# Attention's raw exponentials, turned by a product with a diagonal of row reciprocals

## The chip, the core and the metric

The kernel runs as one program on one core of a Trainium2 chip. The metric is the device time of one execution, in microseconds (us). The core has five engines that run their own queues in order and wait for each other on semaphores: TensorE (PE in the profile; PEld is its weight load), VectorE (DVE), ScalarE (ACT), GpSimd (POOL) and SyncE (SP), which here only issues DMAs.

## The reference, cut to what matters

The model has two blocks, each of two layers, over 512 tokens of width 1024. Three of its attentions go through the function that is changed: one per layer of the first block (8 heads, keys chosen by an index) and one in the second block (16 heads, a band of chunks with a relative bias). What is computed in each of them for a head of 64 columns:

```python
s = einsum('bqhd,bkhd->bhqk', q, k) * scale + bias     # bias: -inf where a key is hidden
p = softmax(s, axis=-1)                                # exp(s - max) / row sum
o = einsum('bhqk,bkhd->bqhd', p, v)
```

## The kernel before, in words

`softmax_attention` is one stage of the program. Stages run one after the other; within a stage each engine has its own instruction list, written out by hand, and the order of the calls in the file is the order of its queue. The stage runs three times: `sparse_attention` twice (8 heads each) and `band_attention` once (16 heads).

The work is cut into items. An item n is a head h and a tile t of 128 queries, four items a head, and item t sees the first (t + 1) x 128 keys, so its width is 128, 256, 384 or 512. An item goes through these steps:

- PE, `scores` (L1256, L1257, L1260): three products in split precision, high by high, high by low and low by high. The third product of a head's first item waits for the lower half of that head's queries (L1259).
- DVE, `mask` (L1342): bias, mask and the row's extreme, from PSUM to SBUF.
- ACT, `exponentials` (L1401): the exponential into one of five tiles `p(n)`, with the row sum beside it.
- DVE, `row_sum` (L1347): the reciprocal of the row sum, into column 3 of the item.
- POOL (L1317): the exponentials of the item, times the reciprocal of their row, in place.
- PE, `turn` (L1268): t + 1 transposes of 128x128 blocks into PSUM, in one of four banks. The identity is the moving operand, the block of `p(n)` the stationary one.
- ACT, `probs_hi` (L1409), and DVE, `probs_lo` (L1354): the upper and the lower part of the turned weights, back to SBUF.
- PE, `head` (L1280): twelve products of values and turned weights per head, in two groups of six; DVE's `copy_head` (L1359) takes the result out.

The engines run these steps shifted against each other: at step n PE issues the scores of item n + 1, the turn of item n - 4 and, twice a head, half of the head products; DVE the mask of n, the reciprocal of n - 1, the lower part of n - 6 and, once a head, the copy; ACT the upper part of n - 5 and the exponential of n.

POOL's queue holds more than the multiply: the lower halves of the values, after each of the first four items (L1300), of the keys, once per two heads after the third item (L1304), and of the queries of the head after next, after a head's fourth item (L1310). ACT makes the upper halves (L1425, L1388, L1393). `K.scr_q` is a buffer of 128x512 that this stage does not use.

Of the kernel before, what the change touches and what calls it, by code (L numbers as in the profile page):

```python
# [14 lines left out]
P = 128  # L15
D = 1024
S = 512
# [200 lines left out]
class Linear:  # L218
# [54 lines left out]
    def bank(self, u):  # L273

        return self.banks[u % len(self.banks)]
# [936 lines left out]
def softmax_attention(K, name, heads, q, k, v_raw, v_parts, scale, bias, out, tiles, k_hi, more_p, bias_source=None):  # L1212
# [4 lines left out]
    sc, ma, ex, no = K.sig("score_product"), K.sig("masked"), K.sig("exponentials"), K.sig("normalised")  # L1217
    tr, ph, pl_, pv, oe = (K.sig(n) for n in ("probs_turned", "probs_hi", "probs_lo", "head_product", "head_copied"))
# [3 lines left out]
    items = [(h, t) for h in range(heads) for t in range(ST)]  # L1222
# [3 lines left out]
    p = lambda n: p_tiles[n % 5]  # L1226
    pt = lambda h, lo: K.scr_r[:, ((h + 1) % 2) * 8 * S + lo * 4 * S:((h + 1) % 2) * 8 * S + (lo + 1) * 4 * S].rearrange(
        "p (b q) -> p b q", b=ST)
    turned = lambda n, w: K.ps[:, (2, 3, 7, 5)[n % 4], 0:w]
    bank = lambda n: K.ps[:, (0, 1, 6)[n % 3], :]  # L1230
    col = lambda n, i: K.cols[:, 4 * (n % 8) + i:4 * (n % 8) + i + 1]
    rows = lambda h: slice(64 * (h % 2), 64 * (h % 2) + 64)
    others = lambda h: slice(64 - 64 * (h % 2), 128 - 64 * (h % 2))
    q_part = lambda h, lo: tiles[2 * (h % 2) + lo]
# [10 lines left out]
    def pe_(pe):  # L1245
        def scores(n):
            h, t = items[n]
            w = (t + 1) * P
            if t == 0:
                pe.wait_ge(qh.sem, qh.at(prepared(h)))  # L1250
                pe.wait_ge(ql.sem, ql.at(prepared(h) - 1))
            if n >= 3:

                pe.wait_ge(ma.sem, ma.at(n - 2))
            q_hi, q_lo = (q_part(h, i)[:, t * P:(t + 1) * P] for i in range(2))
            pe.matmul(bank(n)[:, 0:w], q_hi, k_hi(h // 2)[:, 0:w], start=True, stop=False)  # L1256
            pe.matmul(bank(n)[:, 0:w], q_hi, k(h // 2)[1][:, 0:w], start=False, stop=False)  # L1257
            if t == 0:
                pe.wait_ge(ql.sem, ql.at(prepared(h)))  # L1259
            pe.matmul(bank(n)[:, 0:w], q_lo, k_hi(h // 2)[:, 0:w], start=False, stop=True).then_inc(sc.up(), 1)  # L1260

        def turn(n):
            h, t = items[n]
            pe.wait_ge(no.sem, no.at(n + 1))
            if n >= 4:
                pe.wait_ge(pl_.sem, pl_.at(n - 3))
            for b in range(t + 1):
                ins = pe.transpose(turned(n, S)[:, b * P:(b + 1) * P], p(n)[:, b * P:(b + 1) * P], K.ident[:, :])  # L1268
            ins.then_inc(tr.up(), 1)

        def head(h, blocks):
            if h == 0:
                pe.wait_ge(vl.sem, vl.at(ST))
            pe.wait_ge(pl_.sem, pl_.at(ST * (h + 1)))
            if h >= 1:
                pe.wait_ge(oe.sem, oe.at(h))
            for b in blocks:
                v_hi, v_lo = v_parts(h, b)[:, 0:64], v_parts(h, b)[:, 64:128]
                for m, (v_part, lo) in enumerate(((v_hi, 0), (v_lo, 0), (v_hi, 1))):
                    ins = pe.matmul(K.ps[0:64, 4, b * P:S], v_part, pt(h, lo)[:, b, b * P:S],  # L1280
                                    start=(b == 0 and m == 0), stop=(b == ST - 1 and m == 2), skip_group_check=True)
            if b == ST - 1:
                ins.then_inc(pv.up(), 1)

        scores(0)
        for n in range(N + 9):
            if n + 1 < N:
                scores(n + 1)
            if 4 <= n <= N + 3:
                turn(n - 4)  # L1290
            if n >= 11 and n % ST == 3:
                head(n // ST - 2, (0, 1))
            if n >= 12 and n % ST == 0:
                head(n // ST - 3, (2, 3))

    def g_(g):
        def values_lo(t):
            g.wait_ge(vh.sem, vh.at(t + 1))
            raw, hi, lo = v_raw(t), v_parts(None, t)[0], v_parts(None, t)[1]
            g.tensor_tensor(lo, raw, hi.bitcast(F32), ALU.subtract).then_inc(vl.up(), 1)  # L1300

        def keys_lo(h):
            g.wait_ge(qh.sem, qh.at(prepared(h) - 1))
            g.tensor_tensor(k(h // 2)[1], k(h // 2)[0], k_hi(h // 2).bitcast(F32), ALU.subtract).then_inc(ql.up(), 1)  # L1304

        def queries_lo(h):
            g.wait_ge(qh.sem, qh.at(prepared(h)))
            g.wait_ge(ql.sem, ql.at(prepared(h) - 1))
            g.wait_ge(no.sem, no.n)
            g.tensor_tensor(q_part(h, 1)[rows(h), :], q(h), q_part(h, 0)[rows(h), :].bitcast(F32),  # L1310
                            ALU.subtract).then_inc(ql.up(), 1)
            g.wait_ge(ql.sem, ql.at(prepared(h)))

        for n in range(N):
            g.wait_ge(rs.sem, rs.at(n + 1))
            w = (items[n][1] + 1) * P
            g.tensor_tensor(p(n)[:, 0:w], p(n)[:, 0:w], col(n, 3).to_broadcast([P, w]), ALU.mult).then_inc(no.up(), 1)  # L1317
            if n < ST:
                values_lo(n)
            if n % ST == 2 and n // ST % 2 == 0 and n // ST + 2 < heads:  # L1320
                keys_lo(n // ST + 2)
            if n % ST == 3 and n // ST + 2 < heads:
                queries_lo(n // ST + 2)
# [62 lines left out]
    def s_(s):  # L1386
# [26 lines left out]
        for n in range(N + 5):  # L1413
# [10 lines left out]
            if n < ST:  # L1424
                s.copy(v_parts(None, n)[0], v_raw(n)).then_inc(vh.up(), 1)  # L1425

    K.stage(name, sync=sync_, tensor=pe_, vector=v_, scalar=s_, gpsimd=g_)


# [1082 lines left out]
def first_layer(K, a, l):  # L2512
# [40 lines left out]
    def sparse_values(h, t):  # L2553
        if h is None:
            return [v_sparse[:, t, :, i, :] for i in range(2)]
        return K.hr[:, (8 * t + h) * P:(8 * t + h + 1) * P]

    rounded = lambda c: K.bigr[:, c * S:(c + 1) * S]
    softmax_attention(K, "sparse_attention", 8, lambda h: big(h // 2)[rows(h), :],
                      lambda c: (big(4 + c), rounded(4 + c)),  # L2560
                      lambda t: vt[:, t, 0:512].rearrange("p (h d) -> p h d", d=64), sparse_values,
# [792 lines left out]
def odd_layer(K, a):  # L3354
    big = K.big
    by_head = lambda buf: buf[:, 16 * S:32 * S].rearrange("p (t h i d) -> p t h i d", t=ST, h=16, i=2)

    def band_values(h, t):
        if h is None:
            return [by_head(K.bigr)[:, t, :, i, :] for i in range(2)]  # L3360
        return K.bigr[:, 16 * S + (16 * t + h) * P:16 * S + (16 * t + h + 1) * P]

    rows = lambda h: slice(64 * (h % 2), 64 * (h % 2) + 64)
    rounded = lambda c: K.bigr[:, c * S:(c + 1) * S]
    spare = lambda c: K.hr[:, c * S:(c + 1) * S]
    softmax_attention(K, "band_attention", 16, lambda h: big(h // 2)[rows(h), :],
                      lambda c: (big(8 + c), rounded(8 + c)), lambda t: by_head(K.BIG)[:, t, :, 1, :], band_values, 1.0,
                      lambda h, t: K.head_bias[:, h % 2, (3 - t) * P:S], lambda h: K.t2(h // 2)[rows(h), :],
                      [spare(c) for c in range(4)], lambda c: spare(4 + c % 2), [K.h(6), K.h(7)],
                      bias_source=lambda h: a["rel_bias_tile"][h])  # L3370
# [420 lines left out]
```

## Time and profile before

| | |
|---|---|
| median of 3 runs | 3507.59 us (3504.34 to 3508.31) |
| the profiled execution, its own time | 3513.53 us |
| its span, first to last instruction | 3511.7 us |
| mean granted clock of TensorE | 0.926 of full speed |
| busy: PE, weight loads, DVE, ACT, POOL | 3172.4, 2571.2, 2320.2, 1305.9, 745.6 us |
| POOL's instructions | 684 |

How to read the rows below. The busy time by stretch gives, for a stretch from:to in us of the span, its length and then the busy us and the number of instructions of PE, PEld, DVE, ACT and POOL, the granted TensorE clock (1.00 is 2.4 GHz, 0.50 is 1.2 GHz), the mean share of the DMA engines and GB/s. The timeline gives start, duration, engine, line, operation, out<-in and shape; x4 is four instructions merged into one row, whose duration goes from the first start to the last end; in brackets stands how long the engine sat idle before it and what ended that. Matmuls are pipelined: the duration of one is longer than the distance between the starts of two. The groups by line give line, engine, operation, tiles and shape, the count, and then the busy us and mean ns of one.

### The profile page before, as it was taken

Reading aid. Unit: us, or ns where it says so; the run is one execution under the profiler, and the core shown is the slowest. Engines: PE = TensorE matmul, PEld = TensorE weight load, DVE = VectorE, ACT = ScalarE, POOL = GpSimd, SP = SyncE. Lnnn points to the kernel's source line nnn. Section 1 sums busy time; section 2 is a strip of 40 time slices with the busy share of each in tenths; the row PEclk is TensorE's granted clock in tenths of the full one; section 3 lists DMA queues with packets and bytes.
Section 4 is the critical chain, followed back from the end, with each engine's and each line's share of the span. In section 5 each row is a group of like instructions: output and inputs, shape, how many; then the busy total and the mean of one; then the engine's idle time right before and its main releaser. Section 6 shows DMA issues by size and latency. Waiting matters only on the chain. (4 is left out here: it accounts for less than half of the span.)

```text
span 3511.7 us, 45800 instructions
## 1 busy us (share of the span) xinstructions
PE 3172.4 (90%) x18112; PEld 2571.2 (73%) x18112; DVE 2320.2 (66%) x3546; ACT 1305.9 (37%) x1848; POOL 745.6 (21%) x684
## 2 busy tenths in 40 slices
PE   8987888998997787999897688889999998999999
PEld 7773667886784567887673576778788887787887
DVE  7988746996788655997744875555442595754524
ACT  2224634773222634774421211222232335622322
POOL 0227511001035621000420431201100154511000
PEclk8986888999997897999998899799999999999999
DMA  7740004993642001995121000012222222122222
GB/s 278 251 153 22 1 19 165 374 372 130 216 161 60 1 22 71 369 375 226 61 96 42 2 2 1 2 43 85 85 98 100 100 86 73 59 92 84 96 96 84
DMA packets 62276, 408.70 MB, mean 116 GB/s; under 512 B 7664, under 2 KB 9328, under 8 KB 14960
## 3 DMA queue, kind: packets, MB, share of 16 engines
q1 hardware_dynamic: 56304, 363.84, 28.9%
q0 software_dynamic: 5760, 41.95, 3.5%
q8 instruction: 144, 2.36, 0.3%
q14 instruction: 68, 0.56, 0.1%
HBM read 396.31 MB, written 2.10 MB: 113 GB/s over the span
## 5 line engine op out<-in xcount | busy, mean ns | idle before, releaser
L146 PE MATMUL ps<-t_part,weight_hi 128*128 128x512 f32 x2024 | 803.7, 397 | 36.8 <-DVE scr_part L432 17.4
L148 PE MATMUL ps<-t_part,ring_lo 128*128 128x512 f32 x2024 | 793.9, 392 | 0.0
L147 PE MATMUL ps<-scr_part,weight_hi 128*128 128x512 f32 x1384 | 545.1, 394 | 0.0
L384 ACT CAST weight_hi<-ring 128x2048 fp32r<-128x2048 f32 x140 | 267.7, 1912 | 737.6 <-PE ps L148 737.6
L394 DVE TENSOR_TENSOR ring_lo<-ring,weight_hi 128x2048 fp32r<-128x2048 f32 x140 | 349.1, 2493 | 285.2 <-ACT weight_hi L384 285.2
L146 PEld LDWEIGHTS ps<-t_part,weight_hi 128*128 128x128 f32 x2024 | 384.4, 190 | 120.5 <-DVE ring_lo L404 27.0
L148 PEld LDWEIGHTS ps<-t_part,ring_lo 128*128 128x128 f32 x2024 | 383.9, 190 | 81.4
L147 PEld LDWEIGHTS ps<-scr_part,weight_hi 128*128 128x128 f32 x1384 | 264.5, 191 | 57.7 <-issue 3.3
L147 PE MATMUL ps<-big_part,weight_hi 128*128 128x512 f32 x768 | 300.0, 391 | 0.0
L147 PEld LDWEIGHTS ps<-big_part,weight_hi 128*128 128x128 f32 x768 | 145.1, 189 | 30.3
L190 POOL TENSOR_TENSOR big<-big 128x512 f32<-128x512 f32 x28 | 51.1, 1825 | 459.8 <-ACT big L183 457.6
L926 POOL TENSOR_TENSOR h<-x 128x512 f32<-128x512 f32 x4 | 9.1, 2281 | 648.4 <-DVE x L2377 648.4
L3467 DVE SCALAR_TENSOR_TENSOR big<-ps,rstd 128x512 f32<-128x512 f32 x64 | 44.2, 690 | 146.3 <-PE ps L148 146.2
L577 DVE SCALAR_TENSOR_TENSOR big<-t,c_act,big 128x256 f32<-128x256 f32 x252 | 134.6, 534 | 9.0
L146 PE MATMUL ps<-weight_hi,t_part 128*128 128x256 f32 x384 | 110.6, 288 | 1.4 <-DVE ring_lo L394 1.4
L147 PE MATMUL ps<-ring_lo,t_part 128*128 128x256 f32 x384 | 109.3, 285 | 0.0
L148 PE MATMUL ps<-weight_hi,scr_part 128*128 128x256 f32 x384 | 109.3, 285 | 0.0
L2526 ACT COPY big<-ps 128x512 f32<-128x512 f32 x24 | 14.1, 587 | 226.1 <-PE ps L148 226.1
L2289 DVE TENSOR_TENSOR t_part<-t,weight_hi 128x2048 fp32r<-128x2048 f32 x42 | 95.9, 2284 | 0.0
L2289 DVE TENSOR_TENSOR ring_lo<-ring,weight_hi 128x2048 fp32r<-128x2048 f32 x42 | 95.8, 2284 | 0.0
L2219 PE MATMUL ps<-weight_hi,big_part 128*128 128x512 f32 x232 | 93.0, 401 | 0.0
L2220 PE MATMUL ps<-ring_lo,big_part 128*128 128x512 f32 x232 | 91.6, 395 | 0.0
(676 smaller groups left out, 7149.4 us busy)
## 6 DMA issues: line engine op xcount, KB each, us to landing
ring<-in_w_moe SPq DMA_DIRECT2D x84, 1024.0 KB, 5.0
t<-in_w_moe SPq DMA_DIRECT2D x84, 1024.0 KB, 5.1
ring<-in_w SPq DMA_DIRECT2D x64, 1024.0 KB, 4.8
t<-in_w_ada POOLq DMA_DIRECT2D x40, 1024.0 KB, 5.3
ring<-in_w_in SPq DMA_DIRECT2D x32, 1024.0 KB, 6.7
ring<-in_even_in SPq DMA_DIRECT2D x15, 1024.0 KB, 4.9
ring<-in_qkv SPq DMA_DIRECT2D x12, 1024.0 KB, 4.8
ring<-in_w_out SPq DMA_DIRECT2D x8, 1024.0 KB, 4.8
```

The lines of the kernel that those rows point to most:

```text
L146: pe.matmul(bank, w_hi, x_hi, start=first, stop=False)
L147: pe.matmul(bank, w_hi, x_lo, start=False, stop=False)
L148: return pe.matmul(bank, w_lo, x_hi, start=False, stop=last)
L190: g.tensor_tensor(self.spare(0), self.spare(0), self.spare(c), ALU.add).then_inc(self.added.up(), 1)
L384: s.copy(K.w_hi[:, g % 2, :], K.ring[:, g % NSLOT, :]).then_inc(self.w_hi.up(), 1)
L394: v.tensor_tensor(K.ring_lo[:, g % NSLOT, :], K.ring[:, g % NSLOT, :], K.w_hi[:, g % 2, :].bitcast(F32), ALU.subtract).then_inc(self.w_lo. ...
L577: ins = v.scalar_tensor_tensor(out=part, in0=w[:, k, :], scalar=K.c_act[:, k:k + 1], in1=part, op0=ALU.mult, op1=ALU.add)
L2219: pe.matmul(products(n), h_hi, hi[:, kk, :], start=(k == 0), stop=False)
L2220: pe.matmul(products(n), h_hi, lo[:, kk, :], start=False, stop=False)
L2289: v.tensor_tensor(moe.slot(s)[1], moe.slot(s)[0], moe.hi(s).bitcast(F32), ALU.subtract).then_inc(w_lo.up(), 1)
L2526: return s.copy(big(2 * j + i), ps)
L3467: v.scalar_tensor_tensor(out=o, in0=ps, scalar=0.0, in1=K.rstd[:, :], op0=ALU.max, op1=ALU.mult).then_inc(st.up(), 1)
```

## The change

POOL no longer multiplies the exponentials. It builds, for each item, a diagonal matrix of 128x128: the identity times the item's column of reciprocals, into one of four quarters of `K.scr_q`. PE's turn is no longer a transpose against the identity but a full product of the same blocks with that diagonal, which transposes and normalises at once. As there are four diagonals, POOL waits from item 4 on for the turn of the item four back, which read the quarter last. The exponentials in `p(n)` stay raw.

```diff
     turned = lambda n, w: K.ps[:, (2, 3, 7, 5)[n % 4], 0:w]
     bank = lambda n: K.ps[:, (0, 1, 6)[n % 3], :]
     col = lambda n, i: K.cols[:, 4 * (n % 8) + i:4 * (n % 8) + i + 1]
+    shares = lambda n: K.scr_q[:, n % 4 * P:(n % 4 + 1) * P]
...
             for b in range(t + 1):
-                ins = pe.transpose(turned(n, S)[:, b * P:(b + 1) * P], p(n)[:, b * P:(b + 1) * P], K.ident[:, :])
+                ins = pe.matmul(turned(n, S)[:, b * P:(b + 1) * P], p(n)[:, b * P:(b + 1) * P], shares(n),
+                                start=True, stop=True)
             ins.then_inc(tr.up(), 1)
...
         for n in range(N):
             g.wait_ge(rs.sem, rs.at(n + 1))
-            w = (items[n][1] + 1) * P
-            g.tensor_tensor(p(n)[:, 0:w], p(n)[:, 0:w], col(n, 3).to_broadcast([P, w]), ALU.mult).then_inc(no.up(), 1)
+            if n >= 4:
+                g.wait_ge(tr.sem, tr.at(n - 3))
+            g.tensor_tensor(shares(n), K.ident[:, :], col(n, 3).to_broadcast([P, P]), ALU.mult).then_inc(no.up(), 1)
```

## Rows read from the trace of the kernel before

**Rows 1.** Busy time by stretch: the three attention stages.

```profile
325.60:382.80 57.20, 45.51 (x272) 38.69 (x272) 39.77 (x143) 40.45 (x113) 38.86 (x45) 0.86 0.00 1
1142.60:1199.20 56.60, 44.85 (x272) 37.69 (x272) 39.69 (x143) 40.58 (x113) 38.76 (x45) 0.87 0.00 1
2938.60:3044.50 105.90, 84.89 (x544) 71.42 (x544) 75.13 (x295) 78.76 (x221) 80.76 (x89) 0.92 0.17 51
```

**Rows 2.** Timeline of POOL at the start of the first stage.

```profile
332.10 1.28 POOL L1300 TENSOR_TENSOR h_rounded<-big,h_rounded 128x512 fp32r<-128x512 f32 x1 [0.46 <-ACT h_rounded L1425]
...
340.63 1.25 POOL L1310 TENSOR_TENSOR big_part<-big,big_part 64x512 fp32r<-64x512 f32 x1
...
344.89 1.28 POOL L1310 TENSOR_TENSOR work_rounded<-big,big_part 64x512 fp32r<-64x512 f32 x1 [0.17 <-POOL t L1317]
```

**Rows 3.** Timeline of PE and ACT at the starts: first, first, second, band stage.

```profile
341.93 0.48 PE L1260 MATMUL ps<-rstd_rounded,big_part 128*128 128x128 f32 x1 [2.98 <-POOL big_part L1310]
343.32 0.59 ACT L1409 CAST scr_rounded<-ps 128x512 fp32r<-128x512 f32 x1 [3.11 <-PE ps L1268]
1158.94 0.48 PE L1260 MATMUL ps<-rstd_rounded,big_part 128*128 128x128 f32 x1 [2.98 <-POOL big_part L1310]
2961.12 0.47 PE L1260 MATMUL ps<-h_rounded 128*128 128x128 f32 x1 [3.81 <-POOL h_rounded L1310]
```

**Rows 4.** Busy time by stretch: two heads of the band stage.

```profile
2982.95:2993.72 10.77, 9.78 (x71) 8.48 (x69) 8.80 (x37) 9.15 (x28) 9.42 (x12) 1.00 0.18 51
```

**Rows 5.** Timeline of DVE, ACT and PE in the band stage's steady running.

```profile
2990.70 0.16 DVE L1347 RECIPROCAL cols<-cols 128x1 f32<-128x1 f32 x1 [0.43 <-ACT h L1401]
2992.55 0.62 ACT L1401 ACTIVATE t<-t,cols 128x384 f32<-128x384 f32 x1 [0.97 <-DVE cols L1342]
2993.04 0.33 PE L1260 MATMUL ps<-h_rounded 128*128 128x128 f32 x1 [0.99 <-POOL h_rounded L1310]
2993.21 0.63 PE L1268 MATMUL ps<-ident,t 128*128 128x128 f32 x4
2994.37 0.16 DVE L1347 RECIPROCAL cols<-cols 128x1 f32<-128x1 f32 x1 [0.37 <-ACT t L1401]
2995.43 0.42 DVE L1342 CUSTOM_DVE_ANT_0 t<-ps,t 128x256 f32<-128x256 f32 x1 [0.44 <-PE ps L1260]
```

**Rows 6.** Timeline of PE and DVE at the end of the first stage.

```profile
380.08 1.93 PE L1280 MATMUL ps<-scr_rounded,h_rounded 128*64 128x512 f32 x12 [0.86 <-DVE t L1359]
382.04 0.68 DVE L1359 COPY t<-ps 64x512 f32<-64x512 f32 x1 [2.11 <-PE ps L1280]
```

**Rows 7.** Groups by line and shape: POOL's multiply.

```profile
L1317 POOL TENSOR_TENSOR t<-t,cols 128x512 f32<-128x512 f32 x25 | 26.0, 1042 | 1.2 <-DVE cols L1347 1.2
L1317 POOL TENSOR_TENSOR t<-t,cols 128x384 f32<-128x384 f32 x26 | 21.5, 829 | 4.1 <-DVE cols L1347 4.0
L1317 POOL TENSOR_TENSOR t<-t,cols 128x256 f32<-128x256 f32 x26 | 16.0, 615 | 8.5 <-DVE cols L1347 8.5
L1317 POOL TENSOR_TENSOR t<-t,cols 128x128 f32<-128x128 f32 x26 | 10.4, 401 | 62.0 <-DVE cols L1347 60.4
```

**Rows 8.** Groups by line and shape: identity times a column elsewhere.

```profile
L1131 POOL TENSOR_TENSOR scr_q<-ident,iw 128x128 f32<-128x128 f32 x8 | 2.9, 400 | 0.0
```

**Rows 9.** Timeline of PE: transposes in two stages, full products in a later one.

```profile
342.20 1.08 PE L1268 MATMUL ps<-ident,t 128*128 128x128 f32 x4
...
2220.22 0.39 PE L2966 MATMUL ps<-big 128*128 128x128 f32 x2
2220.45 0.39 PE L2967 MATMUL ps<-big 128*128 128x128 f32 x2
...
2991.39 0.49 PE L1268 MATMUL ps<-ident,t 128*128 128x128 f32 x3
```

**Rows 10.** Busy time by stretch: the first stage, right after POOL frees PE, and on.

```profile
341.90:348.00 6.10, 6.07 (x24) 5.58 (x25) 3.86 (x16) 3.71 (x12) 5.32 (x8) 0.50 0.00 1
348.00:383.00 35.00, 31.46 (x217) 26.29 (x216) 26.75 (x95) 24.44 (x72) 23.36 (x28) 1.00 0.00 1
```

## Prediction

> **What bounds the kernel now.** I went first to the busy time by stretch, for the three stages that run the edited function. They fill 57.2, 56.6 and 105.9 us [rows 1], 219.7 us of a span of 3511.7 us. That is the first thing to see: 6.3% of the span is touched, so 1% of these stages is 2.2 us. In none of them is an engine full: POOL, the engine that is to be relieved, is busy 38.9, 38.8 and 80.8 us [rows 1]. Which wait ends last has to be read in three places: start, steady running and end of a stage.
>
> The start, in the timeline of the first stage. POOL has one long queue: the four normalisations of head 0, between them the four lower halves of the values, the lower half of the keys, and the lower half of the queries of head 2. After a first wait (0.46 us, for ACT) it runs without a gap from 332.10 to the end of that queries' half at 341.88 [rows 2]. PE stands before it, 2.98 us, with the third product of item 8, until 341.93; ACT then waits 3.11 us for a turn that stands behind that product in PE's order [rows 3]. The second sparse stage shows the same 2.98 us, the band stage 3.81 us [rows 3]. So at the start of each stage the length of POOL's queue is the path, and a us off it is a us off the stage.
>
> The steady running, in the band stage. Two heads take 10.77 us (PE busy 9.78, POOL 9.42, ACT 9.15, DVE 8.80) [rows 4]. The timeline shows a loop between ACT and DVE: DVE's reciprocal waits 0.43 us for ACT's exponential, then come the subtraction and the copy of a head in DVE's order, then the mask, and ACT waits 0.97 us for that mask [rows 5]. POOL is in none of these waits. One PE product does wait for POOL, 0.99 us [rows 5]; the mask that it holds back waits 0.44 us for PE [rows 5], but its exponential stands behind others in ACT's queue, which runs there without a gap. So that wait has a cover.
>
> The end: DVE's copies alternate with PE's last products; PE waits 0.86 us for DVE's copy of the last head but one, and the last copy 2.11 us for PE [rows 6]. The last normalisation is not on that chain.
>
> **The change part by part.**
> *POOL's multiply* shrinks to 128 columns for every item. Now it takes 401, 615, 829 and 1042 ns for 128 to 512 columns [rows 7]. The new one, identity times a column into the same buffer, stands in the trace already: 400 ns [rows 8]. Saved per head: 0 + 0.215 + 0.429 + 0.642 = 1.29 us.
> At the start of a stage all four multiplies of head 0 stand in the queue ahead of the awaited half, and no wait lies among them after the first: the reciprocals are there long before POOL comes to them. POOL's ops there overlap by some 0.04 us in both versions. So the half that frees PE ends 1.29 us earlier, in each of three stages: 3 x 1.29 = 3.9 us. Nothing else is late at that point: PE, DVE and ACT are all idle [rows 3].
> In steady running 2 x 1.29 = 2.6 us of POOL's 9.42 us per two heads goes, and this I cost at nothing: what hides it is the loop of ACT and DVE. Were that cover absent, PE's wait of 0.99 us would be gained once per two heads, in 3 + 3 + 7 = 13 pairs after the first: 12.9 us. The bounds are 0 and 12.9; I take 0, since the loop's two waits are read directly. At the end: nothing, for the same kind of reason.
>
> *PE's turn* becomes a full product with the diagonal, 320 blocks in the three stages (10 a head, 32 heads). Transposes: three take 0.49 us and one about 0.27, so their starts lie 0.11 us apart [rows 9]. Full-precision products of the same shape: pairs follow each other at 2220.22 and 2220.45, and two more pairs at .67 and .89, so 0.67 us for six, 0.112 us a product [rows 9]. The difference is at most some 3 ns, 320 x 3 = 1 us, on an engine that waits about 1 us per two heads. I cost it at nothing; bounds 0 and 1 us.
> The Trainium skill speaks against this edit: Perfetto Trace Analysis, Optimizing Tensor Performance, Transposes, asks to use transpose and not a standard matmul, since transposes skip arithmetic. FP8 and Floating Point Precision, TensorE Precision Notes, gives true FP32 four passes; my estimate from that page at 2.4 GHz is 4 x 128 columns = 213 ns a block, some 33 us more on PE. The trace does not agree: 112 ns.
>
> *The new wait.* From item 4 on POOL waits for the turn four items back, since the diagonals have four buffers. Behind it in POOL's queue stand the lower halves of queries and keys; PE's next head waits for those. In steady running the turn four back ends before the reciprocal that POOL needs anyway: the four-block turn of item 27 starts at 2993.21 and is over at 2993.84, the reciprocal of item 31 starts at 2994.37 [rows 5]. So the wait is met. At the start it bites once: the multiply of item 7 must follow the turn of item 3, which begins as soon as POOL frees PE (342.20 [rows 9]) and takes 1.08 us. POOL then does the queries' half of head 3 at about 342.2 + 1.1 - 1.3 + 0.4 = 342.4, against 344.89 now [rows 2]. No cost. The exponentials keep their wait for the turn that frees their buffer. No DMA moves.
>
> *Sum.* 3507.6 - 3.9 = 3503.7 us. Against the profiled execution: span 3511.7 to 3507.8; its own time was 3513.5, that is 1.8 us around the span, and 5.9 above the median of the three runs (3504.3 to 3508.3).
>
> **What can add to it: TensorE's clock.** When POOL lets PE go, the granted clock is 0.50 (1.2 GHz) from 341.9 to 348.0, after the long idle of PE, and 1.00 (2.4 GHz) from there to the end [rows 10]. In those 6.1 us PE is busy 6.07, ACT 3.71, DVE 3.86 [rows 10]: that stretch is PE's. A shorter idle may spare the fall, or the clock may come back sooner or later relative to the work. Next after PE is DVE, so a full clock would give at most 6.1 - 3.9 = 2.2 us a stage, 6.6 in three; by luck of where it falls about 0.6 us a stage either way.
> The Trainium skill has a rule on this: TensorE: Matmul & The Clock Gate, PE-mode transpose, says that transposes do not engage the full clock as matmuls do, so real products would bring it back sooner, by the page up to the 6.6 us above. No run here shows that yet; in steady running the clock is 1.00 with transposes in the stream.
>
> **The rivals.**
> - The clock as well (faster): half clock mostly gone from the three starts. 3503.7 - 6.6 = 3497.1 us. For it: PE's idle shrinks. Against: most of the idle stays, since values and keys still stand before the queries' half.
> - POOL paces the steady running after all: 3503.7 - 12.9 = 3490.8 us. For: POOL 9.42 of 10.77, PE's wait of 0.99. Against: ACT's and DVE's waits name each other.
> - It does not arrive: the starts are held by something that a shorter queue doesn't show (PE's half clock, or POOL's new wait at item 7), and the stage ends as before: 3507.6.
> - Slower: the product costs PE more than its rows elsewhere show, here between scores and head products of another precision. PE has 10.77 - 9.78 = 0.99 us left per two heads, 20 blocks: it decides from 50 ns more a block, 160 in place of 109. At 213 ns, the spacing of the turn at half clock (four in 1.08 [rows 9]), PE needs 2.1 us more, 1.1 over, in 16 pairs 17.6 us: 3503.7 + 17.6 = 3521.3. Against: every run of such products at full clock keeps 0.112.
>
> **How the numbers follow.** Forecast 0.72, clock as well 0.13, does not arrive 0.07, POOL as pace 0.04, dearer product 0.04. The time is the forecast's, 3503.7. The range goes from the clock case, 3497, to the case without gain plus the 2 us by which the runs of before scatter, 3510; POOL as pace and the dearer product stay out. About 0.2% (7.0 us) is what a measurement of this kernel can tell from no change. Faster than 3500.6: POOL as pace 0.04, most of the clock case 0.10, and 0.03 of the forecast's scatter: 0.17. Slower than 3514.6: the dearer product, 0.04. Same: 0.79.
>
> **What would show it.** In the profile after: POOL's line at 400 ns, all 128 columns; PE's wait for the queries' half at each stage's start shorter by 1.3 us; 10.77 us per two heads in steady running, with PE's wait of 0.99 gone or smaller; product starts 0.112 apart; stages of about 55.9, 55.3 and 104.6 us. I am wrong if two heads take clearly less than 10.7 or more than 10.9 us, if the products lie 0.16 us or more apart, if POOL waits for a turn in steady running, or if a later stage changes.

## The result and the profile after

| | before | after |
|---|---|---|
| median | 3507.41 us (3504.34 to 3508.31) | 3524.44 us (3523.16 to 3529.93) |
| after over before, 95% interval | | 1.0053 (1.0036 to 1.0071) |
| span of the profiled execution | 3511.7 us | 3523.8 us |
| the three stages, in the timeline | 57.08 + 56.49 + 105.81 us | 60.57 + 61.49 + 113.79 us |
| two heads in steady running | 10.77 us | 11.83 us |
| PE's instructions in the program | 18112 | 18432 |

The kernel became slower by 17.0 us; the prediction said 3.9 us faster. The three stages together are 16.5 us longer, so the loss lies in them.

First the busy time, of the whole page and by stretch: the three stages (60.65, 61.55 and 113.85 us, the windows cut on the same margins as in [rows 1]), and last two heads of the band stage in steady running. The columns are those of [rows 1].

```profile
PE 3198.9 (91%) x18432; PEld 2608.9 (74%) x18432; DVE 2320.5 (66%) x3546; ACT 1308.4 (37%) x1848; POOL 705.4 (20%) x684
...
323.35:384.00 60.65, 52.23 (x352) 47.51 (x352) 40.15 (x143) 41.62 (x113) 28.84 (x45) 0.90 0.01 1
1140.85:1202.40 61.55, 52.74 (x352) 47.76 (x352) 40.06 (x143) 41.62 (x113) 28.84 (x45) 0.89 0.00 1
2942.65:3056.50 113.85, 100.56 (x704) 90.33 (x704) 75.73 (x295) 81.15 (x221) 61.04 (x89) 0.94 0.16 47
...
2999.42:3011.25 11.83, 11.83 (x91) 10.86 (x90) 8.85 (x38) 9.54 (x29) 6.98 (x12) 1.00 0.14 44
```

POOL is relieved as meant: 28.8 and 61.0 us where [rows 1] had 38.7 to 38.9 and 80.8. DVE and ACT are as they were. PE is the one that changed. In the last row it is busy for all of 11.83 us, against 9.78 of 10.77 in [rows 4], and it runs about 90 instructions per two heads where it ran about 70. The counts of the stages say it exactly: 352 for 272 and 704 for 544, that is 80 + 80 + 160 = 320 more matmuls, one for each turned block, and PEld as many.

The groups by line and shape show the turn itself (L1269) and POOL's multiply (L1320), and the timeline of PE one turn in steady running and what follows it.

```profile
L1269 PE MATMUL ps<-scr_q,t 128*128 128x128 f32 x512 | 77.3, 286 | 1.9 <-POOL scr_q L1320 1.9
L1269 PE MATMUL ps<-scr_q,h 128*128 128x128 f32 x128 | 19.5, 288 | 0.0
L1320 POOL TENSOR_TENSOR scr_q<-ident,cols 128x128 f32<-128x128 f32 x128 | 50.9, 400 | 127.5 <-DVE cols L1350 120.9 <-PE ps L1269 4.2
...
3005.03 1.11 PE L1269 MATMUL ps<-scr_q,t 128*128 128x128 f32 x8
3005.90 1.44 PE L1282 MATMUL ps<-scr_rounded,big_part 128*64 128x512 f32 x6
```

The code calls the product at L1269 320 times; the trace holds 512 + 128 = 640 instructions of it. One full-precision product is thus two load-and-multiply pairs. The turn of a four-block item is the row "x8", 1.11 us; before, it was "x4", 0.63 us [rows 5]. From its first start to the start of the next product, 3005.03 to 3005.90, lie 0.87 us for eight pairs, 0.109 us a pair: one pair takes as long as one transpose did, so a block costs twice a transpose, not 3 ns more.

What waits in steady running, from the same two heads (engine, tile and line <- releaser: us, times, longest):

```profile
POOL scr_q L1320 <- DVE cols L1350: 4.9, 6, 1.5
DVE t L1345 <- PE ps L1261: 1.9, 2, 0.9
ACT scr_rounded L1412 <- PE ps L1282: 1.6, 2, 1.0
```

The wait of PE for POOL [rows 5] is gone, as forecast. But DVE's mask and ACT's cast now wait for PE, and PE itself waits for nobody. The loop of ACT and DVE no longer sets the pace; PE does.

The start of a stage did what was forecast. From the timeline of the first stage:

```profile
337.08 1.26 POOL L1312 TENSOR_TENSOR big_part<-big,big_part 64x512 fp32r<-64x512 f32 x1
338.40 0.33 PE L1261 MATMUL ps<-rstd_rounded,big_part 128*128 128x128 f32 x1 [2.34 <-POOL big_part L1312]
338.56 1.92 PE L1269 MATMUL ps<-scr_q,t 128*128 128x128 f32 x8
340.63 0.40 POOL L1320 TENSOR_TENSOR scr_q<-ident,cols 128x128 f32<-128x128 f32 x1 [1.09 <-PE ps L1269]
```

PE waits 2.34 us for the queries' half of head 2 where it waited 2.98 [rows 3]. The last row is POOL's new wait, at item 7, where the prediction put it. To see each part's share I cut every stage at DVE's masks, in the timeline: start (to the mask of item 8, the first item of head 2), heads 2 and 3 (to the mask of item 16), the rest to the last mask, and the end. In us, the three stages one after the other:

| | before | after | difference |
|---|---|---|---|
| start | 16.80, 16.80, 23.10 | 15.37, 15.52, 21.71 | -4.1 |
| heads 2 and 3 | 11.07, 10.48, 10.46 | 11.72, 12.48, 11.36 | +3.6 |
| rest | 20.02, 20.02, 63.07 | 22.67, 22.67, 69.91 | +12.1 |
| end | 9.19, 9.18, 9.17 | 10.82, 10.82, 10.81 | +4.9 |

The start gives 4.1 us, the sum of the forecast; the three other parts take 20.6, and 16.5 is left.

### The profile page after: what moved, and what is told of

Same layout as the page of the kernel before. It is cut to its first block and busy times, and to the rows that moved or that the text cites. A ratio compares the mean times of both kernels' runs of the same rounds, so it can differ in the third digit from the quotient of the medians.

```text
span 3523.8 us, 46530 instructions
## 1 busy us (share of the span) xinstructions
PE 3198.9 (91%) x18432; PEld 2608.9 (74%) x18432; DVE 2320.5 (66%) x3546; ACT 1308.4 (37%) x1848; POOL 705.4 (20%) x684
```

## The experiments

Three theories stood against each other. A: each full-precision product is two pairs, and PE is full. B: the diagonal's hand-over costs (POOL's new wait for the turn four back, and PE's for the diagonal). C: full-precision products standing between products of reduced precision hold PE up in themselves, whatever their number. Ratios are against the kernel before on the same chip, where its median was 3511.9 us. Stage sums are those of the timeline, 219.4 us before and 235.9 after.

**The product in one pass.** Everything of the change stays, but exponentials and diagonals are written in the reduced format (fp32r), so a block is one instruction.

```diff
-    shares = lambda n: K.scr_q[:, n % 4 * P:(n % 4 + 1) * P]
+    shares = lambda n: K.shares[:, n % 4 * P:(n % 4 + 1) * P]
...
-    p_tiles = [K.T1[:, 1280 + i * S:1280 + (i + 1) * S] for i in (2, 3, 4)] + more_p
+    p_tiles = [K.t1r[:, 1280 + i * S:1280 + (i + 1) * S] for i in (2, 3, 4)] + more_p
...
+    K.scr_q, K.shares = place("scr_q", at["scr_q"], [P, S], F32), place("scr_q_rounded", at["scr_q"], [P, S], F32R)
```

> The changed kernel with the exponentials and the diagonals rounded to fp32r, so that the product of a turn is done in the reduced precision that the kernel's split products use; the turned weights lose the low part of their precision. Theory A (a full-precision product of 128x128 by 128 columns runs as two load-and-multiply pairs, each 0.112 us, so that a turn costs PE 20 x 0.112 = 2.2 us more per two heads and PE becomes the bound): one pair a block again, two heads back to 10.77 us, start of each stage 1.29 us earlier than in the kernel before, 3503.5 us. Theory B (POOL's new wait for the turn four items back, or the diagonals' hand-over, holds the stages): no change from the changed kernel, about 3524 us.

Measured: 3505.94 us, ratio 0.9988 (0.9978 to 0.9999); the stages 214.8 us, 4.6 less than before. Two heads in steady running, by stretch, and one turn of four blocks:

```profile
2986.42:2997.17 10.75, 9.99 (x70) 8.65 (x69) 8.71 (x37) 9.01 (x28) 6.96 (x12) 1.00 0.16 49
...
2989.74 0.63 PE L1269 MATMUL ps<-scr_q_rounded,t_part 128*128 128x128 f32 x4
```

With one instruction a block the pace is back at 10.75 us, though the diagonal, its wait and the products are all there: A's pace, and against B. It does not tell A from C, since these products are no longer of full precision.

**The product without the diagonal.** POOL normalises as before; the turn is a full-precision product with the identity.

```diff
-                ins = pe.matmul(..., shares(n), start=True, stop=True)
+                ins = pe.matmul(..., K.ident[:, :], start=True, stop=True)
...
-            g.tensor_tensor(shares(n), K.ident[:, :], col(n, 3).to_broadcast([P, P]), ALU.mult).then_inc(no.up(), 1)
+            w = (items[n][1] + 1) * P
+            g.tensor_tensor(p(n)[:, 0:w], p(n)[:, 0:w], col(n, 3).to_broadcast([P, w]), ALU.mult).then_inc(no.up(), 1)
```

> The kernel before, POOL's multiply as it was, with the turn as a full-precision product with the identity. Theory A: the whole loss, and without the gain at the starts: two heads 11.8 us, 3507.4 + 17 + 3.9 = about 3528 us. Theory B: as the kernel before, 3507 us.

Measured: 3532.81 us, ratio 1.0066 (1.0050 to 1.0081); the stages 241.4 us, 22.0 more than before.

```profile
3005.51:3017.35 11.84, 11.84 (x91) 10.87 (x90) 8.84 (x37) 9.55 (x29) 9.50 (x12) 1.00 0.17 45
```

The whole loss is there with no diagonal and no new wait: 11.84 us per two heads, end 10.82 us as in the changed kernel. The starts are 16.78, 16.78 and 23.03 us, as before the change. So the product costs 22.0 us, and the diagonal takes some of it back.

**The diagonal without the product.** POOL builds the diagonals and waits as in the change; the turn is the old transpose, and the weights stay unnormalised.

```diff
-                ins = pe.matmul(turned(n, S)[:, b * P:(b + 1) * P], p(n)[:, b * P:(b + 1) * P], shares(n),
-                                start=True, stop=True)
+                ins = pe.transpose(turned(n, S)[:, b * P:(b + 1) * P], p(n)[:, b * P:(b + 1) * P], K.ident[:, :])
```

> The changed kernel with transposes of the raw exponentials against the identity in place of the product: POOL builds the diagonals and waits for the turn four items back as in the change, but nothing multiplies by them, so the softmax is left unnormalised. Theory A: two heads 10.77 us, each stage about 1.3 us shorter at its start than in the kernel before, 3507.4 - 3.9 = 3503.5 us. Theory B: as the changed kernel, about 3524 us.

Measured: 3505.79 us, ratio 0.9983 (0.9974 to 0.9991), that is 6.0 us less (3.2 to 9.1). The starts are 15.36, 15.51 and 21.88 us, 3.95 us less in sum, and two heads take 10.75 us:

```profile
2986.56:2997.31 10.75, 10.07 (x70) 8.48 (x69) 8.71 (x38) 9.00 (x28) 6.95 (x12) 1.00 0.16 49
```

This is the prediction's own case, a product that costs what a transpose costs: its 3.9 us are there, in its place. B falls: POOL's wait for the turn is in this kernel and costs nothing. And with POOL down to 6.95 us, steady running gains 0.02 us: POOL did not pace it. The three stages together are 6.9 us shorter; the 2.7 us beyond the starts lie in heads 2 and 3 and are taken up below, under the clock.

**Each transpose twice.** No product of full precision at all, POOL as before, but two instructions a block. This tells A from C.

```diff
-                ins = pe.matmul(..., shares(n), start=True, stop=True)
+                for again in range(2):
+                    ins = pe.transpose(turned(n, S)[:, b * P:(b + 1) * P], p(n)[:, b * P:(b + 1) * P], K.ident[:, :])
```

> The kernel before with every transpose of a turn issued twice, so that PE gets 20 x 0.109 = 2.2 us more per two heads with no product, no diagonal and no new wait. Theory A (what slows the changed kernel is the time of the second pair on PE, and nothing in the kind of product): as the product alone, about +20 us on the kernel before, two heads 11.7 us. Theory C (a full-precision product among those of reduced precision stalls PE by itself): well under that, since transposes stay transposes.

Measured: 3530.09 us, ratio 1.0064 (1.0045 to 1.0082); the stages 239.3 us, 19.9 more than before.

```profile
3005.54:3017.29 11.75, 11.75 (x90) 10.59 (x89) 8.83 (x38) 9.55 (x29) 9.53 (x12) 1.00 0.15 45
```

Doubled transposes lose what the products lose, within 0.09 us per two heads. The number of instructions does it; C is not needed. The remaining 0.09 us, over 20 blocks, is 4.5 ns a block, of the size of the 3 ns between a transpose and one pair that the prediction had for the whole product.

**Only the wide items twice.** The same, but only for items of four blocks: 8 more transposes per two heads in place of 20.

```diff
+                for again in range(2 if t == 3 else 1):
+                    ins = pe.transpose(turned(n, S)[:, b * P:(b + 1) * P], p(n)[:, b * P:(b + 1) * P], K.ident[:, :])
```

> The kernel before with only the transposes of the widest item of a head issued twice: 8 more per two heads, 8 x 0.109 = 0.87 us. The changed kernel's two heads of 11.83 us, with PE full, less 20 x 0.115, leave 9.53 us of PE's work in the kernel before, so 1.24 us of room. Theory A: the room takes it, two heads stay 10.77 us in steady running; some 1 to 3 us in all at the starts and ends. Without such a room: 16 x 0.87 = +14 us.

Measured: 3515.48 us, ratio 1.0023 (1.0012 to 1.0034); the stages 5.0 us more than before.

```profile
2992.06:3002.92 10.86, 10.65 (x79) 9.35 (x78) 8.81 (x37) 9.34 (x28) 9.43 (x12) 1.00 0.16 51
```

PE does 10.65 - 9.78 = 0.87 us more per two heads, and they take 0.09 us more: nearly all of it goes into PE's free 0.99 us [rows 4]. The ends grow by 0.33 us each, since PE has no such room there, and heads 2 and 3 by 2.2 us in sum. The expectation had 1 to 3 us for the starts and ends; of the 5.0 us, 1.0 are at the ends, 2.2 in heads 2 and 3 and 1.7 in the rest. So PE's cover was as large as the prediction read it; the load put on it was the error.

**The lower halves of the values on DVE.** With the cause settled, the question is whether the start can be had without the product. This kernel takes the old transpose and POOL's old multiply, at full precision, and moves the four lower halves of the values out of POOL's queue to DVE, which is idle there.

```diff
-        def values_lo(t):
-            g.wait_ge(vh.sem, vh.at(t + 1))
...
+        def values_lo(t):
+            v.wait_ge(vh.sem, vh.at(t + 1))
+            raw, hi, lo = v_raw(t), v_parts(None, t)[0], v_parts(None, t)[1]
+            v.tensor_tensor(lo, raw, hi.bitcast(F32), ALU.subtract).then_inc(vl.up(), 1)
...
+            if 3 <= n < 3 + ST:
+                values_lo(n - 3)
```

> The kernel before with the four lower halves of the values at a stage's start made by DVE, which is mostly idle there, in place of POOL. If POOL's queue is the path at the start (as the prediction read it), the queries' half of head 2 ends about 3 us earlier in each sparse stage and about 7 us earlier in the band stage, and most of that is gained: about 3495 us. If the start is held by something else, PE's half clock for one: within 3 us of 3507.

Measured: 3501.65 us, ratio 0.9979 (0.9970 to 0.9989), faster than both kernels. The starts are 15.34, 15.34 and 19.61 us, 6.4 us less in sum, two heads 10.75 us. The gain is well under the work taken from POOL, four operations of 1.28 us in a sparse stage [rows 2], and under the 3 and 7 us a stage that were expected. In the timeline of the band stage's start, POOL and DVE run beside each other:

```profile
2937.61 0.61 POOL L1312 TENSOR_TENSOR t<-t,cols 128x256 f32<-128x256 f32 x1 [1.81 <-DVE cols L1340]
2939.51 1.20 DVE L1353 TENSOR_TENSOR big_part<-big,big_part 128x1024 fp32r<-128x1024 f32 x1
2939.67 1.73 POOL L1312 TENSOR_TENSOR t<-t,cols 128x384 f32<-128x384 f32 x1 [1.46 <-DVE cols L1340]
2941.16 1.32 DVE L1353 TENSOR_TENSOR big_part<-big,big_part 128x1024 fp32r<-128x1024 f32 x1
2941.36 2.25 POOL L1299 TENSOR_TENSOR big_part<-big,h_rounded 128x512 fp32r<-128x512 f32 x1
2943.01 1.68 DVE L1353 TENSOR_TENSOR big_part<-big,big_part 128x1024 fp32r<-128x1024 f32 x1
2943.57 2.02 POOL L1312 TENSOR_TENSOR h<-h,cols 128x512 f32<-128x512 f32 x1
2945.17 1.51 DVE L1353 TENSOR_TENSOR big_part<-big,big_part 128x1024 fp32r<-128x1024 f32 x1
2945.77 2.03 POOL L1305 TENSOR_TENSOR h_rounded<-big,h_rounded 64x512 fp32r<-64x512 f32 x1 [0.17 <-POOL h L1312]
2947.85 0.47 PE L1260 MATMUL ps<-h_rounded 128*128 128x128 f32 x1 [3.47 <-POOL h_rounded L1305]
```

POOL's multiply of 128x512 takes 2.02 us where it took 1.04 [rows 7], the queries' half 2.03 where it took 1.25 [rows 2], so PE still waits 3.47 us. The slower operations are one part. The other is that POOL, with less to do, now runs ahead of its inputs: it waits 1.81 and 1.46 us for DVE's reciprocals. In the first stage these waits are 1.30 and 0.87 us, where POOL before waited once, 0.46 us [rows 2], and its four operations beside DVE's subtractions take 1.5 us more than alone, so there the two parts are about equal.

**Both together.** One-pass products and the values on DVE: to the first edit above comes the move.

```diff
-            if n < ST:
-                values_lo(n)
...
+            if 3 <= n < 3 + ST:
+                values_lo(n - 3)
```

> The kernel with one-pass products and diagonals (the turned weights lose the low part of their precision), with the lower halves of the values on DVE as well. With the values on DVE alone the starts got 1.5, 1.5 and 3.2 us shorter and POOL's ops took up to twice their time while DVE's subtraction ran; the diagonals alone gave 1.3 us each. If the two add: about 9 us in all against the kernel before, ratio 0.9974. If DVE and POOL hold each other up: no better than either, 0.998.

Measured: 3503.04 us, ratio 0.9985 (0.9974 to 0.9995). The starts are 15.16, 15.16 and 19.46 us, only 0.15 to 0.18 better than with the values on DVE alone: the two gains at the start don't add. In this kernel's timeline POOL's waits for the reciprocals have grown to 1.30 and 1.09 us in the first stage and 1.81 and 1.67 in the band stage: a shorter multiply there lengthens a wait. And two of the four multiplies at the start took not 0.40 us, but 0.77 and 0.84 in the first stage and 1.30 and 1.38 in the band stage. The interval covers the ratio of the kernel above, so the shorter multiply is not worth more there than can be measured.

**The lower halves of the values later.** One-pass products; three of the four lower halves stay on POOL, but after items 4, 5 and 6.

```diff
-            if n < ST:
-                values_lo(n)
+            if n in (0, 4, 5, 6):
+                values_lo(max(n - 3, 0))
```

> The kernel with one-pass products and diagonals, POOL's queue reordered: of the four lower halves of the values only the first stays ahead of the queries' half of head 2, the other three follow the diagonals of items 4, 5 and 6. The queries' half then ends 4 us (sparse) and 8 us (band) earlier than in the kernel before; POOL's total work before the first head product is the same, so the queries' half of head 3 becomes late and gives a part back: some 2.5, 2.5 and 3 us are left, ratio about 0.9977.

Measured: 3508.55 us, ratio 0.9990 (0.9978 to 1.0003), not told from no change; the stages are 1.7 us shorter, where some 8 us were expected. The starts are 13.26, 13.26 and 16.25 us, 3.5, 3.5 and 6.9 earlier than before; heads 2 and 3 take 14.14, 13.69 and 16.80 us, 3.1, 3.2 and 6.3 more. In the band stage's timeline:

```profile
2950.94 0.48 PE L1261 MATMUL ps<-h_rounded 128*128 128x128 f32 x1 [0.48 <-POOL h_rounded L1312]
2959.60 1.26 POOL L1312 TENSOR_TENSOR h_rounded<-big,h_rounded 64x512 fp32r<-64x512 f32 x1 [0.17 <-ACT h_rounded L1396]
2960.91 0.47 PE L1261 MATMUL ps<-h_rounded 128*128 128x128 f32 x1 [2.77 <-POOL h_rounded L1312]
```

PE's wait for the half of head 2 falls to 0.48 us, and the half of head 3, now behind the moved halves, is waited for 2.77 us. The wait that was moved came back behind the moved work: POOL's work up to the first head products is all still to be done. Over heads 2 and 3 PE idles 2.9, 1.9 and 3.4 us in the three stages. In the first that is nearly all of the 3.1 us; in the other two the granted clock was lower as well, 0.63 and 0.56 where it was 0.79 before.

## Why the prediction was wrong

*The step that failed* is the term "PE's turn": "pairs follow each other at 2220.22 and 2220.45 ... 0.67 us for six, 0.112 us a product". The rows "x2" were taken as two products; each is one. The same rows could have told it: the loop calls one product at L2966 and one at L2967 by turns, and the rows alternate, "L2966 x2", "L2967 x2" [rows 9]. So two instructions of one line belong to one call. The count says it too, in the trace of before by line:

```profile
L2966 PE MATMUL ps<-big x32: 275/421/582, 2209.2 to 2225.9; 128*128 128x128 f32 x32
```

The line is called 16 times (4 heads, 4 tiles each) and left 32 instructions. By that reading a product is 0.67 / 3 = 0.223 us and a block costs 0.223 - 0.109 = 0.114 us more, 20 x 0.114 = 2.3 us per two heads, against a cover of 0.99. The turn itself measured 0.87 us for the four blocks of an item, two pairs of 0.109 each. The bound "0 to 1 us" was no bound, as both its ends came from the misread rows.

*The rule set aside.* The sentence on four passes (the Trainium skill, FP8 and Floating Point Precision, TensorE Precision Notes) gave by my estimate 213 ns a block; the rows, rightly read, give 223. The words "the trace does not agree" were wrong. The rule of Perfetto Trace Analysis, Transposes (the Trainium skill), held too for operands of full precision: the transpose costs half as much. With operands in the reduced format four products took 0.63 us, as four transposes did, so there no run shows a difference.

*The rival that came out* is the dearer product, with its chance of 0.04. Its threshold of 50 ns a block and its 1.1 us per two heads were right: measured 11.83 - 10.77 = 1.06. It came to 3521.3 us against 3524.4, which is in part luck: it left out the ends, where PE's products stand on the path as well, 1.64 us in each stage, 4.9 in all, and had 17.6 us for the rest where 3.6 + 12.1 = 15.7 came. Its reason, products of another precision around it, was not the cause (doubled transposes lose the same).

*What held.* POOL's queue as the path of the start: 1.43, 1.28 and 1.39 us for a forecast of 1.29 each. POOL's multiply at 400 ns. The new wait: in the changed kernel it comes four times, within 6 us of the moment when POOL lets PE go (4.2 us in all, 1.09 of it at item 7 of the first stage), not in steady running, and costs nothing, as the diagonal alone shows. POOL does not pace the steady running: 10.77 us per two heads became 10.75 with POOL at 6.95. That the loop of ACT and DVE does so while PE has room is left by exclusion; no run shortened the loop itself. The sum but for the failed term: -3.9 us, and the diagonal alone measured -6.0 (-9.1 to -3.2).

*The clock.* In the first stage the half clock (0.50, 1.2 GHz) ended sooner after PE was let go, after 3.6 us in place of 6.1 [rows 10]: in the changed kernel from the first product of item 8 on, and in the diagonal alone from the same point.

```profile
338.40:342.00 3.60, 3.60 (x17) 3.60 (x18) 1.61 (x8) 1.46 (x5) 2.32 (x5) 0.54 0.00 0
342.00:346.00 4.00, 4.00 (x30) 3.59 (x29) 3.11 (x13) 3.62 (x11) 2.88 (x6) 0.99 0.01 2
...
339.93:343.50 3.57, 3.57 (x15) 3.46 (x16) 2.47 (x11) 2.33 (x8) 3.11 (x6) 0.53 0.03 7
343.50:347.50 4.00, 4.00 (x30) 3.43 (x29) 2.83 (x16) 3.48 (x10) 2.74 (x6) 1.00 0.00 0
```

The first two rows are of the changed kernel, with products, the last two of the diagonal alone, with transposes. The half clock lasts equally long with either. With the product alone, which waits 2.98 us at this point as the kernel before did, the clock was 0.50 from 339.65 to 345.65, again some 6 us. So in this stage the sooner end went with the diagonal and its shorter wait, and not with the products. The rule that transposes don't engage the full clock as matmuls do (the Trainium skill, TensorE: Matmul & The Clock Gate, PE-mode transpose) makes no difference in these rows; they hold other products beside the transposes, and a stream of transposes with nothing else in it was not run.

*Heads 2 and 3 of a stage.* The prediction read PE's room of 0.99 us in steady running and took it for the whole stage. Right after the start there is next to none: PE was busy for 10.40 of 10.49 us there in the second stage. The three stages from the mask of item 8 to that of item 16, before, changed, and with the diagonal alone:

```profile
342.45:353.52 11.07, 11.07 (x62) 9.89 (x62) 8.13 (x34) 8.04 (x25) 10.04 (x13) 0.74 0.00 1
1159.45:1169.94 10.49, 10.40 (x61) 9.19 (x61) 8.04 (x34) 8.07 (x25) 9.52 (x12) 0.79 0.01 2
2961.73:2972.18 10.45, 10.38 (x61) 9.15 (x60) 8.06 (x35) 8.07 (x25) 9.47 (x12) 0.79 0.07 25
...
338.76:350.48 11.72, 11.72 (x78) 11.11 (x78) 8.21 (x34) 8.06 (x24) 7.49 (x14) 0.86 0.00 1
1156.41:1168.89 12.48, 12.48 (x78) 11.81 (x78) 8.20 (x33) 8.05 (x24) 7.35 (x13) 0.81 0.01 2
2964.41:2975.76 11.35, 11.35 (x79) 10.74 (x79) 8.18 (x35) 7.93 (x25) 7.26 (x13) 0.89 0.09 24
...
340.27:350.23 9.96, 9.96 (x62) 8.97 (x62) 8.04 (x33) 8.07 (x25) 7.53 (x14) 0.84 0.01 2
1153.34:1162.97 9.63, 9.63 (x62) 8.68 (x62) 8.04 (x34) 7.93 (x25) 7.38 (x13) 0.87 0.01 3
2955.32:2965.05 9.73, 9.73 (x62) 8.77 (x61) 8.06 (x35) 8.08 (x25) 7.26 (x13) 0.85 0.09 29
```

PE is busy nearly all of this stretch in all three, so its length goes with PE's work and with the clock. Length times granted clock is 8.2 to 8.3 us before, 10.1 in the changed kernel and 8.3 to 8.4 with the diagonal alone. By these rows, as an estimate, the +3.6 us of the changed kernel are some 5.5 us of PE's work at the full clock less 2 us of half clock that it was spared, and the diagonal alone is 2.7 us shorter here through the clock. That is where it beat the forecast: the clock, which the sum put at nothing, gave some 0.9 us a stage, close to the 0.6 that the prediction called luck. Why the half clock ended where it did in each stage stays open: no run moved it by itself.

## What to carry to other kernels

Before a price is taken from another line's row, divide the instructions that the trace counts for that line by the calls in the code: a full-precision product here is two load-and-multiply pairs, and a row "x2" is then one product. A scaling folded into a product that also transposes is free only if the product stays at one instruction a block, or if PE has room for the second; look for that room at the stage's end too, where there may be none. Taking work off the queue that holds a stage's start is worth its time only if the work goes to an engine that does not slow that queue, if it does not come to stand before the next wait for the same queue, and only up to the point where the queue begins to wait for its own inputs.

## What the runs showed of the hardware

A product of two full-precision operands of 128x128 ran as two pairs, 0.22 us a block at the full clock, a transpose of the same block as one, 0.11 us; with operands in the reduced format it ran as one (four in 0.63 us, as four transposes).

POOL's operations took about twice as long while DVE subtracted two tiles in SBUF: 1.73 us for 0.83, 2.25 for 1.26, 2.02 for 1.04 and 2.03 for 1.25 in the band stage with the values on DVE. DVE's subtractions of 128x1024 took 1.20 us where none of POOL's operations was under way at their start, and 1.32 to 1.68 where one was. Beside a DVE subtraction that reads one operand from PSUM, POOL kept its time: in the kernel before its multiply of 128x512 at 2990.52 took 1.04 us beside the subtraction (L1354) from 2990.78 to 2991.45. The Trainium skill states it, on the page SBUF — State Buffer, in Who interferes with whom: a DVE instruction with two SBUF inputs contends with a GpSimd instruction that reads SBUF, and the port pair that they share is an exclusive lock. The rows agree by their overlap in time: each of POOL's four operations takes 0.78 to 0.99 us more, and the subtraction that was under way at its start still had 0.9 to 1.1 us to go. No run isolates it.
